# First output product's last four units by token tile, with the normed first tile's transposes ahead of the last tile product

### Which function is being tuned?

```python
def first_block(...):
    for layer in range(DEPTH):
        mix = mamba2_mixer(h, ...)      # layer 0; ends with  return y @ w_out
        ...                             # layer 1: stick_breaking_attention
        h = layer_norm(DEEPNORM_ALPHA * h + mix, ln_mix_g[layer], ln_mix_b[layer])
        h = layer_norm(DEEPNORM_ALPHA * h + squared_relu_mlp(h, mlp_w1[layer], mlp_w2[layer]),
                       ln_mlp_g[layer], ln_mlp_b[layer])
```

### What was edited?

Four units (2, 6, 3, 7) instead of two run token tile by token tile: all four parts of t = 0, then `tile_done`, then the parts of t = 1. The transposes of the normed t = 0, which `mlp` began with, are issued ahead of the last of these parts, `out_tile(7, 1)`; for the second call of `mlp` they are issued in front of the call. `last_two` becomes `last_units` with a count. Programs of the other engines are unchanged.

```diff
-            def last_two(part):
-
-                part(0, 0)
-                part(1, 0).then_inc(S["tile_done"], 1)
-                part(0, 1).then_inc(S["unit_done"], 1)
-                part(1, 1).then_inc(S["unit_done"], 1)
+            def last_units(part, count=2):
+
+                for n in range(count):
+                    last = part(n, 0)
+                last.then_inc(S["tile_done"], 1)
+                for n in range(count):
+                    part(n, 1).then_inc(S["unit_done"], 1)
...
-            out_unit(2)
-            out_unit(6)
-            last_two(lambda n, t: out_tile(3 + 4 * n, t))
+            for n in (2, 6, 3, 7):
+                last = out_tile(n, 0)
+            last.then_inc(S["tile_done"], 1)
+            for n in (2, 6, 3):
+                out_tile(n, 1).then_inc(S["unit_done"], 1)
+            to_T_tile(1, 0, h, 0, 0)
+            out_tile(7, 1).then_inc(S["unit_done"], 1)
...
-                to_T_tile(r, 0, h, 4 * r - 4, 0)
                 between()
...
+            to_T_tile(3, 0, h, 8, 0)
             mlp(1, 3, second_sum)
```

More of the change, by code:

```diff
@@ L1093, in mlp @@
                     down(e - 2)
-                last_two(lambda n, t: down_tile(CHUNKS - 2 + n, t))
+                last_units(lambda n, t: down_tile(CHUNKS - 2 + n, t))
             mlp(0, 1, lambda: None)
@@ L1180, in _ @@
             sb_values(SB_PAIRS - 1)
-            last_two(lambda n, t: o_tile(1 + 2 * n, t))
+            last_units(lambda n, t: o_tile(1 + 2 * n, t))
             def second_sum():
@@ L1394, in _ @@
             pe.wait_ge(S["gate_read"], 8)
-            last_two(lambda n, t: tile_N(at("up_b", n), t, tiles(ybTh, ybTl), 0, 4,
+            last_units(lambda n, t: tile_N(at("up_b", n), t, tiles(ybTh, ybTl), 0, 4,
                                          [[PS[:, 4 + 2 * n + b, :] for b in range(TT)]], True, True))
```

### Where does the old version spend its time?

One profiled execution on the slowest core, in us unless ns is written; L12 is line 12 of the kernel. 1 busy time (PEld: TensorE's weight loads), 2 busy tenths in 40 slices (PEclk: granted clock), 3 DMA queues, 4 the chain that ended last, 5 costly groups with the idle time before them and its releaser, 6 DMA issues.

```text
span 1416.2 us, 19145 instructions
## 1 busy us (share of the span) xinstructions
PE 1338.2 (94%) x8068; PEld 1169.5 (83%) x8068; DVE 992.2 (70%) x1112; ACT 752.4 (53%) x788; POOL 173.4 (12%) x183
## 2 busy tenths in 40 slices
PE   7999999999999988899999899999999899999995
PEld 7999877899997877699998698788877788888884
DVE  6987664677878655557855745647557688989895
ACT  6666763244442677344444345725324577676773
POOL 0002452200001035300000100016100000000000
PEclk9999999999999999999999989999999999999997
DMA  8542324477876432357775353321243599999991
GB/s 327 180 179 93 116 75 166 163 283 285 312 289 243 159 109 90 149 196 279 268 254 194 114 196 123 104 90 60 91 177 134 190 354 352 340 352 335 353 355 72
DMA packets 41625, 290.30 MB, mean 205 GB/s; under 512 B 4637, under 2 KB 5045, under 8 KB 7488
## 3 DMA queue, kind: packets, MB, share of 16 engines
q1 hardware_dynamic: 35568, 252.76, 48.3%
q0 software_dynamic: 5968, 36.27, 6.8%
HBM read 286.90 MB, written 2.11 MB: 204 GB/s over the span
## 4 chain that ended last, share of the span: by engine, by line
PE 82%; DVE 10%; ACT 4%; POOL 2%; issue 1%; DMA 1%; POOLq 0%; SPq 0%; DVEq 0%; ACTq 0%
PE banks L815 23%; PE banks L817 23%; PE banks L816 23%; PE banks L1346 2%; DVE w_lo L1552 2%; PE banks L1442 1%; POOL neg_log L2310 1%; DVE conv L1902 1%; PE banks L1487 1%; PE banks L1136 1%; PE banks L967 1%; ACT w_hi L383 1%; ACT L580 1%; DVE pre_norm L1706 1%; POOL tiny L2287 1%
## 5 line engine op out<-in xcount | busy, mean ns | idle before, releaser
L1552 DVE TENSOR_TENSOR w_lo<-raw,w_hi 128x2048 fp32r<-128x2048 f32 x237 | 543.2, 2300 | 128.6 <-ACT w_hi L383 126.7
L383 ACT ACTIVATE w_hi<-raw 128x2048 fp32r<-128x2048 f32 x237 | 449.5, 1909 | 16.7 <-DMA raw<-weights 16.7
L815 PE MATMUL banks<-hT_hi,w_hi 128*128 128x256 f32 x1120 | 323.6, 289 | 3.6 <-DVE w_lo L1583 3.6
L816 PE MATMUL banks<-hT_lo,w_hi 128*128 128x256 f32 x1120 | 319.2, 285 | 0.0
L817 PE MATMUL banks<-hT_hi,w_lo 128*128 128x256 f32 x1120 | 319.1, 285 | 0.0
L815 PEld LDWEIGHTS banks<-hT_hi,w_hi 128*128 128x128 f32 x1120 | 217.2, 194 | 9.3 <-issue 6.1
L816 PEld LDWEIGHTS banks<-hT_lo,w_hi 128*128 128x128 f32 x1120 | 217.3, 194 | 1.3
L817 PEld LDWEIGHTS banks<-hT_hi,w_lo 128*128 128x128 f32 x1120 | 216.9, 194 | 0.0
L815 PE MATMUL banks<-w_hi,hT_hi 128*128 128x512 f32 (+1 forms) x240 | 92.2, 384 | 14.5 <-DVE hT_lo L1558 9.1
L815 PE MATMUL banks<-w_hi,group_T_hi 128*128 128x512 f32 x248 | 99.9, 403 | 0.7 <-ACT scatter L777 0.7
L815 PE MATMUL banks<-w_hi,act_hi 128*128 128x512 f32 x256 | 100.1, 391 | 0.4 <-DVE act_lo L1762 0.4
(11 more groups left out here) (408 smaller groups left out, 2242.0 us busy)
## 6 DMA issues: line engine op xcount, KB each, us to landing
raw<-weights SPq DMA_DIRECT2D x238, 1024.0 KB, 4.9
mod_raw<-weights POOLq DMA_DIRECT2D x24, 1024.0 KB, 5.1
ln_gain_bias<-ln_rows POOLq DMA_DIRECT2D x4, 1024.0 KB, 7.1
h<-x SPq DMA_DIRECT2D x2, 512.0 KB, 3.9
h<-x POOLq DMA_DIRECT2D x1, 1024.0 KB, 5.5
rms_gain<-rms_rows POOLq DMA_DIRECT2D x2, 512.0 KB, 6.3
h_rows<-h POOLq DMA_DIRECT2D x1, 1024.0 KB, 4.4
bias_rows<-bias_table POOLq DMA_DIRECT2D x1, 1024.0 KB, 11.8
```

Of the source, the lines that this page charges most:

```text
L383: A(hi[u % RING][:, :], raw[u % RING][:, :], ACT.Copy).then_inc(S["w_hi_done"], 1)
L815: mm(out, a[0], b[0], start=start, stop=False)
L816: mm(out, a[0], b[1], start=False, stop=False)
L1552: tt(lo[u % RING][:, :], raw[u % RING][:, :], hi[u % RING][:, :].bitcast(F32), ALU.subtract).then_inc(S["w_lo_done"], 1)
```

### What were the times without the change?

| | us |
|---|---|
| median of 3 runs | 1422.5 |
| lowest and highest | 1417.75 and 1423.56 |
| profiled execution, its own time | 1418.12 |
| span of the profiled execution | 1416.2 |
| PE busy | 1338.2 (94%) |
| DVE busy | 992.2 (70%) |
| ACT busy | 752.4 (53%) |
| mean granted clock of TensorE | 0.973 |

### Did it help?

The kernel now needs 0.87% more time.

The changed kernel is slower: ratio to the kernel before 1.0087, 95% interval 1.0063 to 1.0111, median 1435.6 us (1430.5 to 1437.3, seven runs) against 1422.5. Measured once more on one chip with three of the experiments, it was 1.0106 (1.0088 to 1.0124), median 1436.1 against 1421.2. The forecast was 1433.5, 13 us over a base of 1420.

What follows compares the result with a forecast made beforehand. PE, busy 94% of the span, was taken as the bound. Stall 10.2, last tile 2.4 and up tiles 0.5 summed to 13.1 us; between profiled-run and median bases this gave 1433.5 us, range 1427 to 1441.

Steps and rivals of the forecast that it cites:

- No gain to be given back or taken in the MLP: First MLP stage, 265.59 to 448: PE busy 161.62 of 162 us, waiting once for 0.4 us, so delays carry through.
- The gate: Before the first norm, DVE's split of unit 34 waits for its load, held until unit 2 finishes: norm 6.5 us later.
- PE's wait and what is queued behind it: Before the transposes PE idles 9.4 us for `h`; the last tile, second `pre_norm` and later work wait behind.
- The clock: After PE's idle the granted clock falls: 2.4 us for the last tile plus 0.5 for the up tiles.
- The last tile: Tile (7, 1), behind the transposes: twelve matmuls at the 1.2 GHz level, 2.4 us added.
- The up tiles: First 48 MLP matmuls, after 2.7 us of idle: a possible slow start, at most 4.5 us, taken as 0.5.
- the stall: From the delayed norm to the first MLP product: 10.2 us later at an unchanged clock.
- Rival A: Norm starts at `tile_done` because unit 34's load is no gate: +0.5 us, 1418.6 to 1423.0; chance 0.08.
- Rival B: Stall before the MLP, but the clock stays whole: +10.2 us, 1428.3 to 1432.7; chance 0.15.
- Rival C: Clock falls for the up tiles too: up to 4.5 us more, 17.1 in all, 1435.2 to 1439.6; chance 0.2.
- Rival D: Delay partly given back downstream, or a lucky clock elsewhere, so under 7 us remain; chance 0.04.
- The base: Whole-kernel time to add to: forecast 1433.5 lies between 1431.2 from the profiled run and 1435.6 from the median.

Runs made afterwards that it cites:

- experiment 1: Changed kernel with the weight split of unit 34 put behind the first norm on ACT and DVE; ratio 0.9998 to the kernel before.
- experiment 5: Kernel before, with only the load of unit 34 waiting for one or two more finished units; ratios 1.0032 and 1.0091 to the kernel before.
- experiment 7: Changed kernel with unit 2 done first with both token tiles, an edit on PE alone; ratio 1.0062, run again 1.0033, to the kernel before.
- experiment 2: Changed kernel with unit 34's split behind the norm and `hT_lo` of tile 0 ahead of `pre_norm` of tile 1; ratio 0.9984, again 0.9979, to the kernel before.

### Why was the prediction right, step by step?

- **No gain to be given back or taken in the MLP:** right. The same busy time and the same 0.4 us wait as in the earlier trace rows. From the last of the 48 up-tile matmuls to the second norm it is 173.8 us in every profile of every kernel.
- **The gate.** Right, and the step on which it all hung. The load of unit 34 waits for the fifth output unit to be done with both tiles. Forecast: the norm 6.5 us later; measured 6.3 (22.9 against 16.6). The load took 4.88 us from the last matmul of (2, 1), which ends at 259.34, to ACT's start, not 5.01, and ACT and DVE were within 0.1 us of the rows. Experiments 1, 5 and 7 show it from three sides: without the gate no loss, with the gate alone a distance that grows by as much as the norm is late, and with unit 2 done first, and so the fifth `unit_done` early, a norm that is not late. The estimate from the Trainium skill, page "DMA: Bandwidth & Descriptors", section "Anatomy of one DMA — SWDGE (gpsimd) path", 4.4 us for a transfer issued by GpSimd, was further off than the row for this load on SyncE's queue.
- **PE's wait and what is queued behind it.** Forecast 9.4 us idle, measured 9.2. In the forecast the lift adds 3.7 to the gate's 6.5. Measured apart: the order alone 6.4 (31.8 less 25.4), the transposes alone 3.6, both with the clock kept up 9.8 (35.2 less 25.4), against 10.2 forecast.
- **The clock.** The last tile: forecast 2.4, measured 2.6 between the filled and the unfilled kernel, transposes and tile together. The up tiles: forecast 0.5, measured 1.5, the only term that was off by more than 0.4 us. I had weighed a slow start as a mere possibility; it came in each profile in which PE had idled 3.7 us or more before the transposes (and in one kernel, experiment 7, with 1.0), and not in the filled kernel's, where matmuls filled the gap. The sum, 13.9 by the two profiles, is 0.8 over the forecast 13.1: 0.4 less in the stall, 0.2 more in the last tile, 1.0 more in the up tiles.
- **Rival A** (norm at `tile_done`) was worked out at +0.5 and falls for the change itself; experiment 1 made its case, a norm that starts at `tile_done`, real and gave +0.2 us in the distance and 0.9998. That the early norm gains nothing by itself is so shown, and experiment 2 shows the reason given for it: DVE's order.
- **Rival B** (clock whole) is excluded by the rows of the last tile. **Rival C** (slow up tiles) came in part: 1.5 of the 4.5 us. **Rival D** (given back) isn't seen: 1144.9 us remain behind the up tiles in both profiles. The prediction says that its range leaves out some of C, but C's highest time, 1439.6, lies inside 1441.
- **The base.** The prediction was put between the profiled run and the median; the median of after came out 2.1 us over it, which is the base: 1422.5 + 13.1 is 1435.6. That the two medians differ by just the forecast 13.1 is luck in its last digit: the profiles give 13.9, the ratio 12.4, and the second measurement 14.9 (1436.1 against 1421.2).

### What carries over to other kernels?

A ring of buffers counts finished units, so an order that leaves more units half finished also holds back the loads that wait for their slots. Before moving a tile, look for the next wait on the same count, and for what stands behind the consumer of that load in its engine's program: here a norm that needed no weights stood behind a weight split. An event that comes earlier is worth something only to the engine that is next ready to use it; both the norm and the MLP product were held by DVE's own order. Moving the split (on DVE and ACT) and `hT_lo` (on DVE) turned a loss of 0.9% into a gain of 0.2%, with intervals that end just under 1.

### What did the runs show of the hardware?

- The granted clock makes the same instructions take different times in places far from any edit: the attention stretch 146.5 to 151.6 us, the stretch of the second block's convolution 94.6 to 99.3, the start of tile (2, 0) 239.8 to 246.2, with the busy times of the other engines unchanged in the two stretches. One profile's span can't decide a matter of 5 us here; the distance within a stage could, repeating within 0.15 us.
- Filling PE's gap with 38 matmuls whose results nobody reads kept the clock at its 2.4 GHz level and won 4.1 us where it was put (2.6 and 1.5), but nothing in the total, in two measurements of six runs each. I had not expected that, and its cause is open: later stretches were slower at a lower granted clock in both profiles, and as slow in some profiles without the filler.
- With unit 2 first, PE idled only 1.0 and 2.7 us around a last tile at full pace, and the up tiles still took 7.2 us, in both profiles; with the transposes alone moved, it idled 2.9 and 2.7 and they took 5.7. The length of the gaps alone does not tell whether the clock falls.
